# State-space stage: POOL instead of DVE adds the causal masks to the decay rows

## The chip, the cores and the metric

The kernel runs on one core of one Trainium2 chip. The metric is the device time of one execution in microseconds (us). Before the change the median of three runs is 1336.99 us (1334.86 to 1337.26).

## The reference, cut to what matters

The reference computes two layers of one transformer-like block and then one layer of a second block, in float32, for 256 tokens of width 1024. The change lies in the second block, in its state-space branch. That branch has 32 heads in 4 groups, runs once forward and once backward over the tokens, and adds the two:

```python
def segsum_exp(a_cs):
    diff = a_cs[..., :, None] - a_cs[..., None, :]
    mask = jnp.tril(jnp.ones((q, q), dtype=bool))
    return jnp.where(mask, jnp.exp(jnp.where(mask, diff, 0.0)), 0.0)
...
lmat = segsum_exp(a_cs)
cb = jnp.einsum('bclgn,bcsgn->bgcls', cc, bc)
y_diag = jnp.einsum('bgcls,bgrcls,bcsgrp->bclgrp', cb, lmat, xc)
```

So every output token needs, per head and direction, the exponential of a difference of cumulative decays for each source token, zero where the source lies on the wrong side, times a product `cb` that a group's heads share, and then a sum over source tokens. The kernel treats all 256 tokens as one chunk.

## The kernel before, in words

Each engine has a program of its own, written out in order; semaphores tie them together. There is no planner. Weights come as 1 MB panels through a ring of SBUF slots (`load`, line 343, on the sync queue). ACT copies a panel to a rounded high part (`split_hi`, line 409), DVE subtracts that to get the low part (`split_lo`, line 414), and PE runs three matmuls for each product (lines 419 to 421).

The state-space stage has 16 units e = 0 to 15: unit e = 2*hu + st is head group hu (4 heads) and source tile st (128 source tokens on the partitions). Unit e uses buffer e % 4. The buffer has a part `eb_far` (4 heads x 256 target tokens) and a part `eb_near` (4 heads x 128 target tokens, those of the source tile itself, in the other direction). What happens to a unit, in order:

- The sync queue fetches its cumulative decays from DRAM (`dscr`) with a broadcast to all partitions: two DMAs, far and near (`fetch`, line 1457). For e of 4 and more it waits until PE has used unit e - 4 (`e_used`). Units 0 and 1 are fetched during the convolution that precedes the stage, units 2 and 3 when the convolution is done.
- The masks: a constant of 0 or a large negative value is added to the 128 target tokens of the source tile, on far (line 1994) and on near (line 1995), each 4 heads x 128 = 512 columns. This is the function that moves.
- ACT takes the exponential with a bias per source token (`decay`, lines 1768 and 1769, eight instructions). These instructions wait for `e_mask`.
- DVE adds near to far (line 2004) and multiplies with `cb` (line 2005); the function is `weigh2`, called weighing below.
- PE multiplies with the inputs `xt` (line 1612). For st = 1 this ends the output of the head group, which DVE takes from PSUM (`take_y`, line 2013).

PE's program puts a weight panel of other projections between any two head groups, and at every second one `prepare` (lines 1581 and 1590), whose results ACT copies (lines 1751 to 1755). ACT's order for head group hu is: copy of a z panel (line 1778), decay 2*hu+2, for odd hu those copies, decay 2*hu+3, `split_hi`. DVE's order before the change is: weighing 2*hu, mask 2*hu+2, `split_lo`, weighing 2*hu+1, mask 2*hu+3, `take_y` of head group hu-1.

The stage before it is a depthwise convolution on DVE (line 1958, eight taps for a panel), interleaved with attention. There PE transposes softmax rows (line 1556) after DVE's copy of line 1975. POOL works early in the first block's two layers (a rope multiplication in line 429 and window sums in lines 441 to 454) and issues a few DMAs; its last instruction is the store of the decays to DRAM (line 1506).

Of the kernel before, what the change touches and what calls it, by code (L numbers as in the profile page):

```python
# [9 lines left out]
ALU = mybir.AluOpType  # L10
# [4 lines left out]
P = 128  # L15
# [24 lines left out]
C_ID, C_BD, C_ROT, C_ONE, C_COS, C_SIN, C_CCOS, C_CSIN, C_CAUS, C_CMPM, C_VALID, C_EPS, C_LEPS, C_MF, C_MB, C_SG, C_NM, C_RC, C_RM, CN = (  # L40
    0, 128, 256, 384, 512, 768, 1024, 1040, 1056, 1184, 1216, 1217, 1218, 1219, 1347, 1475, 1476, 1477, 2501, 2503)
# [55 lines left out]
def build(nc, a, out, layers=DEPTH):  # L97
    ctx = ExitStack()

    def sb(name, shape, dt=F32):  # L100
        return ctx.enter_context(nc.sbuf_tensor(name, shape, dt))

    def sem(name):
        return ctx.enter_context(nc.semaphore(name))

    with ctx:
# [17 lines left out]
        cst = sb("cst", [P, CN])  # L124
# [286 lines left out]
        def split_lo(dve, m, k):  # L411

            dve.wait_ge(hi_done, 4 * m + k + 1)
            nc.vector.tensor_tensor(w_lo(m, k), w_raw(m, k), w_hi[slot(k)][:, :].bitcast(F32),  # L414
                                    ALU.subtract).then_inc(lo_done, 1)
# [967 lines left out]
        db_ready = [sem(f"db_ready{i}") for i in range(4)]  # L1383
        e_mask = sem("e_mask")
# [46 lines left out]
        eb_far = [v[:, 0:4 * T].rearrange("p (h t) -> p h t", h=4) for v in eb]  # L1431
        eb_near = [v[:, 4 * T:6 * T].rearrange("p (h t) -> p h t", h=4) for v in eb]
# [61 lines left out]
        def pool_second(pool):  # L1494

            pool.wait_ge(x_ready, 16 * layers)
            pool.dma_start(lc2, a["lc2"]).then_inc(lc2_ready, 16)

            pool.wait_ge(x_ready, XR)
            pool.dma_start(dist.rearrange("p t a s -> p (t a s)"), a["dist"]).then_inc(dist_ready, 16)  # L1500
            for i in range(2):
                for c0 in (0, 258):
                    last = nc.gpsimd.memset(up[i][:, :, c0:c0 + 2], 0.0)
            last.then_inc(pads_ready, 1)
            pool.wait_ge(dt_done, 1)
            pool.dma_start(dscr, dw[5]).then_inc(d_stored, 16)


        def pe_second(pe):
# [362 lines left out]
        def dve_second(dve):  # L1872
# [111 lines left out]
                if i == 4:  # L1984
                    dt_bias()

            def mask(e):

                st = e % 2
                far, near = eb_far[e % 4][:, :, st * P:(st + 1) * P], eb_near[e % 4]  # L1990
                dve.wait_ge(db_ready[e % 4], 32 * (e // 4 + 1))
                mf, mb = [cst[:, c:c + P].unsqueeze(1).to_broadcast([P, 4, P]) for c in (C_MF, C_MB)]
                m_far, m_near = (mf, mb) if st == 0 else (mb, mf)
                nc.vector.tensor_tensor(far, far, m_far, ALU.add)
                nc.vector.tensor_tensor(near, near, m_near, ALU.add).then_inc(e_mask, 1)

            def weigh2(e):

                st, g = e % 2, e // 4
                if e % 4 == 0:  # L2000
                    dve.wait_ge(cb_done, g + 1)
                dve.wait_ge(e_exp, e + 1)
                own = eb_far[e % 4][:, :, st * P:(st + 1) * P]
                link(nc.vector.tensor_tensor(own, own, eb_near[e % 4], ALU.add))
                nc.vector.tensor_tensor(eb_far[e % 4], eb_far[e % 4], cb[:, g % 2, st, :].unsqueeze(1).to_broadcast([P, 4, T]), ALU.mult)\
                    .then_inc(e_mul, 1)

            def take_y(hu):

                dve.wait_ge(e_used, 2 * hu + 2)  # L2010
                for c in range(2):
                    b = 2 * hu + c
                    last = nc.vector.scalar_tensor_tensor(xb[:, b, :], xb[:, b, :], lc2[:, L2_DS + b:L2_DS + b + 1],
                                                          bank[hu % 4][:, c * T:(c + 1) * T], ALU.mult, ALU.add)
                last.then_inc(y_out, 1)


            mask(0)
            mask(1)
            for hu in range(8):  # L2020
                weigh2(2 * hu)
                if hu < 7:
                    mask(2 * hu + 2)
                if 0 < hu < 7:
                    split_lo(dve, M2, 24 + hu)
                weigh2(2 * hu + 1)
                if hu < 7:
                    mask(2 * hu + 3)
                if hu:
                    dve.wait_ge(xt_mm1, (hu - 1) // 2 + 1)  # L2030
                    take_y(hu - 1)
# [117 lines left out]
        @block.gpsimd  # L2149
        def _(pool):  # L2150
            link = Chain(pool, pool_links, 0)

            pool.dma_start(ccol[:, :], a["ccol"]).then_inc(c_loaded, 16)
            nc.gpsimd.memset(ub, 0.0)
            nc.gpsimd.memset(wb[0], 0.0)
            nc.gpsimd.memset(kbd[:, :, :], 0.0)
            nc.gpsimd.memset(hs[:, :, :, :], 0.0)
            nc.gpsimd.memset(k_lo[0].bitcast(F32), 0.0)
            link(nc.gpsimd.memset(wb[1], 0.0))
            for l in range(layers):  # L2160

                pool.wait_ge(x_ready, 16 * l + 8)
                pool.dma_start(lc[:, :], a["lcs"][l]).then_inc(lc_ready, 16)
                pool_rope(pool, l)
                pool_window(pool, l, link)
            pool_second(pool)
# [57 lines left out]
        @block.vector  # L2224
        def _(dve):
            link = Chain(dve, dve_links, DVE_LINKS)
            for kc in range(KC):

                dve.wait_ge(x_turned, kc // 2 * 2 + 2)
                nc.vector.tensor_copy(x[:, kc, :], bank[kc // 2][:, (kc % 2) * T:(kc % 2 + 1) * T]).then_inc(x_ready, 1)  # L2230
            dve.wait_ge(c_loaded, 16)

            dve.wait_ge(cact_ready, 1)

            for n, pair in enumerate((0, 2, 3)):
                for half in range(2):
                    dve_mod(dve, pair, first_sums[:, 2 * n:2 * n + 2, :], half)
                if pair == 2:
                    split_lo(dve, 0, 0)
                if pair == 0:  # L2240

                    dve.wait_ge(mod_used, 4)
                    dve.sem_inc(mod_used, 2)
                    dve.sem_inc(mod_links, 6)
            dve_modc(dve, modc_ready, 1, 48, ccol[:, 2 * KC:2 * KC + 16], 3)
            nc.vector.scalar_tensor_tensor(gcol[:, 0:KC], modc[:, 8:16], 1.0, ccol[:, KC:2 * KC], ALU.add, ALU.mult).then_inc(gcol_ready, 1)
            dve.wait_ge(gcol_ready, 1)
            split_lo(dve, 0, 1)
            for l in range(layers):
                link.layer(l)  # L2250
                dve_layer(dve, l, link, l + 1 < layers)
                link.end()
            dve_second(dve)
# [90 lines left out]
```

## Time and profile before

| what | value |
| --- | --- |
| median of three runs | 1336.99 us |
| profiled execution, span from first to last instruction | 1329.4 us |
| profiled execution's own time | not recorded apart from its span; the runs are some 7.6 us longer than the span |
| PE busy | 1241.3 us, 93% |
| DVE busy | 933.6 us, 70% |
| ACT busy | 620.7 us, 47% |
| POOL busy | 48.2 us, 4% |
| stage of the 16 units | 892 to 974 us of the span |
| mean granted PE clock | 0.966 of full |

Busy time is the sum over an engine's instructions, so it says how full the engine is, and not whether something waits for it. In the rows below a bracket at the end of a timeline row gives the idle time of that engine just before the instruction and the instruction that ended it.

### The profile page before, as it was taken

How to read it: one execution, taken by the hardware profiler on the slowest of the kernel's cores; microseconds unless marked ns; L12 is line 12 of the kernel's file. 1: busy time of each engine (PE TensorE's matmuls, PEld its weight loads, DVE VectorE, ACT ScalarE, POOL GpSimd, SP SyncE). 2: the span in 40 equal slices, each digit the busy share in tenths (PEclk: the TensorE clock that was granted, in tenths of full speed). 3: DMA queues.
4: the chain of work that ended last, by engine and by line, in shares of the span. 5: the costliest groups of instructions: out<-in, count | busy, mean ns of one | idle time of the engine just before them, and what ended most of it. 6: DMA issues, size and time to landing. Idle time of an engine off the chain costs nothing.

```text
span 1329.4 us, 21440 instructions
## 1 busy us (share of the span) xinstructions
PE 1241.3 (93%) x8834; PEld 1140.5 (86%) x8834; DVE 933.6 (70%) x1223; ACT 620.7 (47%) x828; POOL 48.2 (4%) x54
## 2 busy tenths in 40 slices
PE   6699999999999999999999998998889997999997
PEld 6688879998988888999998987886779986899996
DVE  5888787768879885855557469878865554755553
ACT  2444344444443624444444443488875523544432
POOL 1004000000000320000000000000000000000000
PEclk8799999999989999999999998999989988999999
DMA  9752366667666315455555532446644442455520
GB/s 379 300 228 96 130 250 242 234 255 282 246 242 246 135 64 201 159 187 179 181 219 207 190 127 95 158 162 228 224 177 148 175 159 95 159 191 189 181 105 32
DMA packets 43631, 247.84 MB, mean 186 GB/s; under 512 B 4160, under 2 KB 12368, under 8 KB 15520
## 3 DMA queue, kind: packets, MB, share of 16 engines
q1 hardware_dynamic: 43104, 244.57, 49.8%
q0 software_dynamic: 448, 2.14, 0.4%
q8 instruction: 59, 0.97, 0.3%
q14 instruction: 20, 0.16, 0.0%
HBM read 245.58 MB, written 1.11 MB: 186 GB/s over the span
## 4 chain that ended last, share of the span: by engine, by line
PE 70%; DVE 16%; DMA 7%; ACT 4%; issue 3%; SPq 0%; POOL 0%; DVEq 0%; ACTq 0%
PE bank L419 14%; PE bank L421 14%; PE bank L420 14%; PE bank L722 11%; PE bank L723 5%; DMA arena<-in_modw 5%; DVE ring_w L414 4%; PE bank L805 2%; DVE macc L1057 2%; DVE arena L1958 1%; PE bank L846 1%; DVE arena L1057 1%; ACT w_hi L409 1%; DMA arena<-dscr 1%; PE bank L514 1%
## 5 line engine op out<-in xcount | busy, mean ns | idle before, releaser
L414 DVE TENSOR_TENSOR ring_w<-raw,w_hi 128x2048 fp32r<-128x2048 f32 x170 | 389.4, 2294 | 159.3 <-ACT w_hi L409 158.6
L409 ACT ACTIVATE w_hi<-raw 128x2048 fp32r<-128x2048 f32 x170 | 323.9, 1909 | 139.7 <-PE bank L421 123.0
L722 PE MATMUL bank<-act,w_hi 128*128 128x512 f32 x768 | 281.8, 408 | 17.1 <-DVE arena L1340 5.9
L419 PE MATMUL bank<-act,w_hi 128*128 128x256 f32 x800 | 236.4, 295 | 8.8 <-DVE act L1078 7.2
L419 PE MATMUL bank<-ff_hi,w_hi 128*128 128x256 f32 (+1 forms) x816 | 230.9, 283 | 1.0 <-issue 1.0
L421 PE MATMUL bank<-ff_hi,ring_w 128*128 128x256 f32 (+1 forms) x816 | 231.3, 283 | 0.0
L420 PE MATMUL bank<-ff_lo,w_hi 128*128 128x256 f32 (+1 forms) x816 | 231.3, 283 | 0.0
L420 PE MATMUL bank<-act,w_hi 128*128 128x256 f32 x800 | 228.8, 286 | 0.0
L421 PE MATMUL bank<-act,ring_w 128*128 128x256 f32 x800 | 228.5, 286 | 0.0
L723 PE MATMUL bank<-act,ring_w 128*128 128x256 f32 x768 | 218.1, 284 | 0.0
L722 PEld LDWEIGHTS bank<-act,w_hi 128*128 128x128 f32 x768 | 146.5, 191 | 57.1 <-issue 10.9
L419 PEld LDWEIGHTS bank<-act,w_hi 128*128 128x128 f32 x800 | 155.5, 194 | 18.4 <-issue 16.6
L419 PEld LDWEIGHTS bank<-ff_hi,w_hi 128*128 128x128 f32 x816 | 156.0, 191 | 3.1 <-issue 1.1
L420 PEld LDWEIGHTS bank<-act,w_hi 128*128 128x128 f32 x800 | 156.2, 195 | 0.1
L420 PEld LDWEIGHTS bank<-ff_lo,w_hi 128*128 128x128 f32 x816 | 156.2, 191 | 0.0
L421 PEld LDWEIGHTS bank<-ff_hi,ring_w 128*128 128x128 f32 x816 | 156.2, 191 | 0.0
L421 PEld LDWEIGHTS bank<-act,ring_w 128*128 128x128 f32 x800 | 155.8, 195 | 0.0
L723 PEld LDWEIGHTS bank<-act,ring_w 128*128 128x128 f32 x768 | 148.5, 193 | 0.0
L1012 ACT ACTIVATE arena<-bank 128x256 f32<-128x256 f32 x96 | 36.6, 382 | 153.7 <-PE bank L723 153.3
L1057 DVE SCALAR_TENSOR_TENSOR macc<-arena,cact,macc 128x512 f32<-128x512 f32 x105 | 78.8, 751 | 3.3
L419 PE MATMUL bank<-mix_hi,w_hi 128*128 128x256 f32 x256 | 75.2, 294 | 3.2 <-DVE mix_lo L2104 3.2
L420 PE MATMUL bank<-mix_lo,w_hi 128*128 128x256 f32 x256 | 73.4, 287 | 0.0
(324 smaller groups left out, 1695.2 us busy)
## 6 DMA issues: line engine op xcount, KB each, us to landing
raw<-in_panels SPq DMA_DIRECT2D x170, 1024.0 KB, 4.8
arena<-in_modw SPq DMA_DIRECT2D x48, 1024.0 KB, 6.8
mixf<-dscr SPq DMA_DIRECT2D x8, 512.0 KB, 4.3
arena<-dscr SPq DMA_DIRECT2D x8, 512.0 KB, 4.9
mixf<-dscr SPq DMA_DIRECT2D x8, 256.0 KB, 5.7
arena<-dscr SPq DMA_DIRECT2D x8, 256.0 KB, 6.1
cst<-in_cst SPq DMA_DIRECT2D x1, 1251.5 KB, 7.8
arena<-in_x SPq DMA_DIRECT2D x1, 1024.0 KB, 5.1
```

Of the source, the lines that this page charges most:

```text
L409: nc.scalar.activation(w_hi[slot(k)][:, :], w_raw(m, k), ACT.Copy).then_inc(hi_done, 1)
L414: nc.vector.tensor_tensor(w_lo(m, k), w_raw(m, k), w_hi[slot(k)][:, :].bitcast(F32), ALU.subtract).then_inc(lo_done, 1)
L419: nc.tensor.matmul(o, wh, xh, start=start, stop=False, skip_group_check=skip)
L420: nc.tensor.matmul(o, wh, xl, start=False, stop=False, skip_group_check=skip)
L421: return nc.tensor.matmul(o, wl, xh, start=False, stop=stop, skip_group_check=skip)
L514: last = nc.tensor.matmul(bank[7][:, bass.ds(col + 2 * n + c, 1)], src[:, n, c * P:(c + 1) * P], ones[:, 0:1], start=True, stop=True)
L722: nc.tensor.matmul(bank[4 + c][:, :], wh[:, s:s + P], act2[:, kc, :, :], start=kc == 0, stop=False)
L723: last = nc.tensor.matmul(bank[4 + c][:, 0:T], wl[:, s:s + P], act_hi[:, kc, :], start=False, stop=kc == KC - 1)
L805: mm = lambda o, w, x, first=False, last=False: nc.tensor.matmul(o, w, x, start=first, stop=last, skip_group_check=True)
L846: last = nc.tensor.matmul(o[:, s:s + 65], pt[2 * g + br][:, c], vt[:, 0, 2 * br + g, :], start=True, stop=tt == 0)
L1012: nc.scalar.activation(fr[par][:, c * T:(c + 1) * T], bank[4 + c][:, T:2 * T], ACT.Copy).then_inc(ff_cross, 1)
L1057: ins = nc.vector.scalar_tensor_tensor(o, src, c, o, ALU.mult, ALU.add)
```

## The change

`mask` leaves DVE's program and becomes `pool_mask` in POOL's. POOL runs it for all 16 units in order, after its last DMA, each waiting for the unit's two fetches. The two additions, their operands and the semaphore `e_mask` that ACT waits for stay as they are. DVE's program keeps the order of all that is left.

```diff
@@ pool_second @@
             pool.dma_start(dscr, dw[5]).then_inc(d_stored, 16)
+            for e in range(16):
+                pool_mask(pool, e)
+
+        def pool_mask(pool, e):
+
+            st = e % 2
+            far, near = eb_far[e % 4][:, :, st * P:(st + 1) * P], eb_near[e % 4]
+            pool.wait_ge(db_ready[e % 4], 32 * (e // 4 + 1))
+            mf, mb = [cst[:, c:c + P].unsqueeze(1).to_broadcast([P, 4, P]) for c in (C_MF, C_MB)]
+            m_far, m_near = (mf, mb) if st == 0 else (mb, mf)
+            nc.gpsimd.tensor_tensor(far, far, m_far, ALU.add)
+            nc.gpsimd.tensor_tensor(near, near, m_near, ALU.add).then_inc(e_mask, 1)
@@ dve_second @@
-            def mask(e):
...
-            mask(0)
-            mask(1)
             for hu in range(8):
                 weigh2(2 * hu)
-                if hu < 7:
-                    mask(2 * hu + 2)
                 if 0 < hu < 7:
                     split_lo(dve, M2, 24 + hu)
                 weigh2(2 * hu + 1)
-                if hu < 7:
-                    mask(2 * hu + 3)
                 if hu:
```

## Rows read from the trace of the kernel before

**Rows 1.** The page, busy time of each engine: us, share of span, instructions.

```profile
PE 1241.3 (93%) x8834; PEld 1140.5 (86%) x8834; DVE 933.6 (70%) x1223; ACT 620.7 (47%) x828; POOL 48.2 (4%) x54
```

**Rows 2.** Waits, 885 to 985 us: who waited for whom, us in total, times, longest.

```profile
ACT arena L1768 <- DVE arena L1995: 11.5, 7, 2.4
PE bank L1612 <- DVE mixf L2005: 9.6, 4, 2.7
DVE arena L1994 <- DMA arena<-dscr: 7.8, 3, 2.8
```

**Rows 3.** Timeline of the sync queue: start us, us to issue, DMAs.

```profile
898.69 3.69 SPq L1457 DMA_DIRECT2D mixf<-dscr  x4
...
911.83 1.83 SPq L1457 DMA_DIRECT2D arena<-dscr  x4
...
934.17 1.82 SPq L1457 DMA_DIRECT2D arena<-dscr  x4
```

**Rows 4.** One beat: chain (first row), DVE timeline, ACT timeline; start us, us.

```profile
912.19 4.68 DMA arena<-dscr
...
916.89 0.69 DVE L1994 TENSOR_TENSOR arena<-arena,cst 128x512 f32<-128x512 f32 x1 [2.52 <-DMA arena<-dscr]
...
918.11 2.28 DVE L414 TENSOR_TENSOR ring_w<-raw,w_hi 128x2048 fp32r<-128x2048 f32 x1
...
922.17 0.68 DVE L1994 TENSOR_TENSOR arena<-arena,cst 128x512 f32<-128x512 f32 x1
...
914.54 1.90 ACT L409 ACTIVATE w_hi<-raw 128x2048 fp32r<-128x2048 f32 x1
...
918.23 0.51 ACT L1768 ACTIVATE arena<-arena 128x256 f32<-128x256 f32 x1 [1.30 <-DVE arena L1995]
...
923.49 0.51 ACT L1768 ACTIVATE arena<-arena 128x256 f32<-128x256 f32 x1 [2.39 <-DVE arena L1995]
...
926.28 1.90 ACT L409 ACTIVATE w_hi<-raw 128x2048 fp32r<-128x2048 f32 x1
...
931.81 0.60 ACT L1751 ACTIVATE arena<-bank 128x512 f32<-128x512 f32 x1 [0.39 <-PE bank L1581]
```

**Rows 5.** Stretches: us, busy (instructions) of each engine, PE clock, DMA share, GB/s.

```profile
956.00:974.20 18.20, 12.55 (x87) 8.60 (x83) 15.32 (x20) 14.59 (x29) 0.00 (x0) 0.81 0.67 260
974.20:1000.00 25.80, 25.80 (x205) 25.38 (x203) 15.53 (x11) 17.19 (x17) 0.00 (x0) 1.00 0.35 123
```

**Rows 6.** Line 1457, issue to landing: last two DMAs of units 7, then 1.

```profile
DMA to landing us min/median/max: 6.3/6.8/7.4
...
DMA to landing us min/median/max: 6.9/6.9/7.0
```

**Rows 7.** POOL timeline, then DVE timeline, where both work: start us, us.

```profile
87.58 1.51 POOL L429 TENSOR_TENSOR arena<-arena,cst 128x512 f32<-128x512 f32 x1 [0.45 <-PE bank L541]
...
116.39 2.66 POOL L445 TENSOR_TENSOR arena<-arena 128x256 f32<-128x256 f32 x1
...
129.88 1.04 POOL L450 TENSOR_TENSOR arena<-arena 128x512 f32<-128x512 f32 x1
...
87.96 1.67 DVE L1119 TENSOR_TENSOR arena<-arena 128x512 f32<-128x512 f32 x1
...
115.73 2.72 DVE L414 TENSOR_TENSOR ring_w<-raw,w_hi 128x2048 fp32r<-128x2048 f32 x1
...
130.97 0.56 DVE L1152 TENSOR_TENSOR arena<-bank,fac 128x384 f32<-128x384 f32 x1
```

**Rows 8.** Timelines of DVE, PE, DVE and ACT up to the first beat.

```profile
867.68 3.25 DVE L1958 SCALAR_TENSOR_TENSOR arena<-arena 128x256 f32<-128x256 f32 x8 [0.51 <-ACT arena L1718]
...
874.35 0.85 PE L1556 MATMUL bank<-cst,arena 128*128 128x128 f32 x6 [1.83 <-DVE arena L1975]
...
895.39 0.69 DVE L2004 TENSOR_TENSOR mixf<-mixf 128x512 f32<-128x512 f32 x1 [4.67 <-ACT mixf L1769]
...
906.71 0.50 ACT L1768 ACTIVATE mixf<-mixf,arena 128x256 f32<-128x256 f32 x1
```

More of the change, by code:

```diff
@@ L1985, in dve_second @@
                     dt_bias()
-            def mask(e):
[L1989 to L1995, printed above, removed]
             def weigh2(e):
```

## The prediction

> **What bounds the kernel now.** I read the page's busy shares, then the waits of the state-space stage, then each engine's order of work there. Over the whole span PE is busy 93%, DVE 70%, POOL 4% [rows 1]: POOL has the room for the masks. But a share over the span says nothing about one stage, and in 892 to 974 us PE does stand still. The waits there [rows 2] show a ring in which nobody is busy all the time: ACT's exponentials (line 1768) wait 11.5 us for DVE's second mask (line 1995), DVE's first mask (line 1994) waits 7.8 us for the broadcast rows from DRAM, PE's products with the decays (line 1612) wait 9.6 us for DVE's weighing (line 2005). The sync queue shows the ring's beat: the fetch of unit 6 goes out at 911.83, of unit 10 at 934.17 [rows 3], and of unit 14 at 955.81, so four units take 22.34 and 21.64 us. The reader is to see that each of these fetches waits for PE to finish with the buffer four units back.
>
> I follow one beat, times from t0 = 911.83 [rows 4]. The rows of unit 6 land at 916.87 (the chain's 912.19 + 4.68), t0 + 5.0. DVE's masks run from 916.89, and ACT's decay 6 starts at 918.23 (t0 + 6.4). ACT's decay 7 starts only at 923.49, after an idle 2.39 us: its mask stands behind DVE's split_lo 26 (918.11) and weighing 5, and starts at 922.17. From there ACT has work without a gap: decay 7 takes 926.28 - 923.49 = 2.79, the split and the z copy 2.27, decay 8 another 2.8, then come the copies that let PE go on (931.81, after 0.39 for PE), and 2.36 later is the next t0. **So the stage is paced by when decay 7 can start**, t0 + 11.66, and by ACT's run after it, 10.7 with the 0.39 in it. The same start is t0 + 11.46 in the second beat (945.63) and + 11.58 in the third (967.39); there are three such beats. Behind the stage PE is busy all 25.80 of 25.80 us [rows 5] and its later waits follow one another by dependence, so what the stage gains or loses stays till the end.
>
> **What is removed.** 32 mask additions of DVE, 0.68 us each at a spacing of 0.60 (917.50 - 916.89), 16 pairs of 1.2 = 19 us of DVE. Most of that is no gain of time: DVE's freed time lies where DVE then waits for ACT. What goes is the order "mask 7 behind weighing 5". Without DVE's queue, what is late next for decay 7 is the transfer: the last of the four DMAs of units 6 and 7 is issued at 913.2 and takes 7.4 [rows 6], landing at 920.6 = t0 + 8.8.
>
> **What is added on POOL.** 32 additions of 128x512. Nearest rows: one of that size, behind another, 1.04 us (the two start 1.12 apart), and line 429, in place with a broadcast operand like the mask, 1.51 [rows 7]; at 85.87, behind a wait and with only a PSUM-fed DVE instruction beside it, line 429 shows 1.26. I take 1.05 for an instruction and 2.2 for a pair, because 1.51 is explained below; the high end is 1.26 and 2.5. Lower than 1.04 no row of that size goes. Nothing else is queued on POOL then: its last instruction before is the DMA at 832.13. The new wait on db_ready stands at the head of POOL's queue alone. One semaphore step is moved from DVE to POOL; the row for POOL to DVE shows 0.10 us (line 429 from 85.87, 1.26 long, then line 1117 at 87.23), as between DVE and ACT.
>
> **What it does to DVE.** This is the term that decides. POOL and DVE hold each other up when both read two tensors of SBUF [rows 7]. DVE's line 1119 takes 1.67 at 87.96, beside POOL's addition of 87.58, and 0.69 at 434.77, with POOL idle; POOL's 1.51 there begins under DVE's line 1117, which ends at 87.92, and 1.51 less that 0.34 is 1.17. POOL's 256-column addition takes 2.66 at 116.39 under DVE's split (115.73, 2.72 where 2.28 is usual). Three line-1057 instructions take 3.16 at 112.65, where one has a mean of 0.75. So whoever has started finishes first, and the two then take turns, one instruction each. DVE's line 1152 with a PSUM operand keeps its 0.56 at 130.97 while POOL adds. In the stage, split_lo and both halves of the weighing read two SBUF tensors; take_y (PSUM) doesn't.
>
> The Trainium skill, "GPSIMD Engine Reference", section "Elementwise — side-by-side cycle accounting", speaks against the move by itself: it measures a two-tensor addition at 1.96 times DVE's time. On DVE's 0.68 that is an estimate of 1.34 us, where the row of this case has 1.04; by the rule each pair costs 0.6 more, and the whole sum would come to about 1349 us instead of the one below.
>
> **The sum, in three places.**
>
> (a) Entry. Masks 0 and 1 no longer wait for DVE's turn at 888 but run when their rows land: 858.3 + 6.2 = 864.5 and 859.8 + 6.9 = 866.7 [rows 6]. DVE's split holds till 862.90 + 2.28 = 865.2; mask 0 then takes to 867.3, mask 1 begins 867.4. DVE's convolution wants to start at 867.68 [rows 8], gets its first tap at 868.4, and its second waits for the last mask, to 869.9 (0.4 a tap): +0.7 and +1.1 = **+1.8**. DVE is on the chain here: PE stands idle 1.83 before 874.35 for DVE's line 1975 [rows 8], which is behind this convolution, and is full till the stage begins. Bounds 0 (no collision) and 2.2 (a whole pair in front of the taps). The two pairs taken from 888 to 891 give nothing back: decay 0 starts later, at 892.42, by ACT's copies and PE's transposes.
>
> (b) Ramp to the first beat. All is 1.8 later: decay 0 ends for weighing 0 at 895.39 + 1.8 = 897.2 [rows 8], unit 3's rows land at 896.8 (887.2 + 7.8 before). Mask 3 (896.9 to 898.0) is ahead of weighing 0, they take turns (weighing 0.65, mask 1.1, weighing 1.2), and weighing 0 ends at 900.95, where the shift alone would give 897.34 + 1.8 = 899.1. PE's unit 0 takes 1.1 behind it (897.6 to 898.69 before) and the fetch of unit 4 goes out at 902.05, where it was 898.69 [rows 3]. Unit 4's rows need 4.5 from there (899.1 + 4.1 - 898.69): 906.55. Mask 4's first half takes 906.7 to 907.8; ACT begins split_hi 25 at 904.43 + 1.8, less the 0.3 between decays 2 and 3 that mask 3's earlier end closes, and is done 1.8 later, 907.75, so DVE's split_lo 25 comes between the halves for 2.2, and mask 4 ends at 911.05. Decay 4 could have begun at 908.2. It began at 906.71 before [rows 8], 5.12 ahead of t0: 911.1 + 5.1 = 916.2, **+4.4 with (a) in it**. If mask 4's second half slips in ahead of the split, it is +2.2; that is the low end, and 4.4 + 4 x 0.2 the high one.
>
> (c) The beats. From t0: rows land + 5.05. split_lo 26 runs as soon as ACT's half of the split is done (914.54 + 1.8 before; 0.35 sooner, since decay 5 need not wait for its mask [rows 4]), + 4.2 to + 6.4. Mask 6 first half to 7.45, weighing 5 first half to 8.1, mask 6 second half to 9.2, weighing second half to 10.35, mask 7 (landed + 8.8) to 12.5. Decay 6 runs 9.2 to 12.0, **decay 7 starts at + 12.6** instead of + 11.66, 11.46 and 11.58. Beat 1: +0.94 less the 0.39 for which ACT waits for PE today = +0.5; beats 2 and 3: +1.1 and +1.0. In the other half of a beat (masks 8 and 9) mask 8 ends near t0 + 16.5 and ACT wants it at + 17.7: hidden, 1.2 to spare.
>
> Sum: 4.4 + 0.5 + 1.1 + 1.0 = **+7.0 us**. The profiled span is 1329.4, the median of the three runs 1337.0; the 7.6 between them lies around the span and is not touched. 1337.0 + 7.0 = **1344.0 us**.
>
> **The rivals.** First, not slower: POOL and DVE mostly miss each other. Then decay 7 is bound by its transfer, t0 + 8.8 + 2.2 = 11.0: 0.6, 0.4 and 0.5 gained, and 0.2 at mask 3, together -1.7: 1335.3. It decides if the POOL instruction in place finds the interface free at t0 + 5; for it speaks that POOL holds it 2.2 of 5.5 us a unit, against it that ACT starts split_lo just then in each beat. Even this best case is bounded by the landings, within 0.2% (2.7 us, about what these runs can tell from no change). Second, DVE keeps the interface over its back-to-back instructions and POOL gets it at the end of a burst: entry and ramp 0, but mask 6 starts after weighing 5 at + 8.3, ends + 10.5, decay 7 at + 13.3: 3 x 1.7 = +5.1, 1342.1. Against it: line 1119's 1.67. Third, a mask instruction of 1.26: four of them stand before decay 7, 3 x 0.8, one pair in (b) more, 0.8: +3.2, 1347.2. PE's longer waits could add a slower clock (0.81 of full in the last stretch of the stage [rows 5]), up to 1.5 more: 1349.
>
> **How the numbers follow.** Forecast with (b) at either end (1341 to 1345) 0.40; POOL at the end of bursts 0.12; slower masks or clock 0.18; misses, near 1335.3, 0.28, of which 0.12 end lower than -2.7 (PE's 2.7 us stalls of line 1612 go [rows 2], and with them the slower clock behind them); a mixture near +2, 0.02. The range 1334.5 to 1349 leaves out the lower part of the misses. Faster by over 0.2%: 0.12; within: 0.18; slower: 0.70.
>
> **What would show it.** Right: line 1958's taps after 867.7 longer by about 1.8 us and PE's idle before the transposes near 3.6; POOL's mask instructions in a mix of 1.05 and over 2 us; DVE's weighing halves of 1.1 to 2.3; the fetch of unit 6 near 916; beats of 22.8; decay 6 and 7 back to back but starting later. Wrong: mask instructions all at 1.05 with DVE's forms unchanged; beats under 21.6; or a stage that loses and a tail that gives it back.

## The result and the profile after

The changed kernel takes 1343.78 us (median of four runs, 1342.62 to 1346.91). In turns with it the kernel before took 1335.92; the ratio is 1.0068 (95% interval 1.0049 to 1.0088), slower by 9.1 us (6.5 to 11.8). The forecast was 1344.0, slower, in a range of 1334.5 to 1349.0. The time was met more closely than its terms were, as the comparison of the steps shows. The 7.0 us that the prediction added lie inside the interval of the 9.1, at its low side.

The page after, busy us of each engine (share of the span) and instructions, answers [rows 1]:

```profile
span 1340.8 us, 21440 instructions
PE 1245.3 (93%) x8834; PEld 1142.7 (85%) x8834; DVE 932.2 (70%) x1191; ACT 620.9 (46%) x828; POOL 101.6 (8%) x86
```

DVE lost 32 instructions of 0.68 us, 22 us of work, and its busy time fell by 1.4 us. The work left DVE's program and came back as time in which DVE's other instructions stood in front of a busy interface. POOL's 32 instructions added 53.4 us, 1.67 us each.

The sync queue after (start us, us to issue), for [rows 3]:

```profile
861.44 2.29 SPq L1457 DMA_DIRECT2D mixf<-dscr  x4
...
892.88 1.83 SPq L1457 DMA_DIRECT2D arena<-dscr  x4
...
919.45 2.63 SPq L1457 DMA_DIRECT2D arena<-dscr  x4
...
942.57 2.71 SPq L1457 DMA_DIRECT2D arena<-dscr  x4
...
965.77 2.71 SPq L1457 DMA_DIRECT2D arena<-dscr  x4
```

The first row is the fetch of units 0 and 1, the next of 2 and 3; the other three begin the beats. Beats are 23.12 and 23.20 us, where they were 22.34 and 21.64. I measure the stage from the first of these rows to DVE's double split behind the last unit (984.33 after, 972.95 before). That **stretch** is 122.89 us after and 115.05 before: +7.84. The spans differ by 11.4 us; 3.54 of that is already there at the first fetch (861.44 against 857.90), before POOL's first mask. The programs do the same work up to there, and in the experiments the same point lies anywhere from 857.1 to 863.6. Behind the stage nothing comes back: from the double split to the end it is 356.5 us in both.

Before the first beat, mask 4 on POOL and DVE's split_lo 25, after:

```profile
911.50 1.30 POOL L1517 TENSOR_TENSOR mixf<-mixf,cst 128x512 f32<-128x512 f32 x1 [6.90 <-DMA mixf<-dscr]
912.75 1.30 POOL L1518 TENSOR_TENSOR mixf<-mixf,cst 128x512 f32<-128x512 f32 x1
...
912.99 3.21 DVE L414 TENSOR_TENSOR ring_w<-raw,w_hi 128x2048 fp32r<-128x2048 f32 x1 [2.62 <-ACT w_hi L409]
```

Here both halves of the mask are done first and the split waits, 3.21 us instead of 2.29.

The entry, DVE's and PE's timelines after (start us, us; in brackets the idle time before), for [rows 8]:

```profile
871.23 5.27 DVE L1970 SCALAR_TENSOR_TENSOR arena<-arena 128x256 f32<-128x256 f32 x8 [0.51 <-ACT arena L1730]
...
879.91 1.08 PE L1568 MATMUL bank<-cst,arena 128*128 128x128 f32 x6 [3.85 <-DVE arena L1987]
```

The eight taps take 5.27 instead of 3.25 us, and PE's idle time before the transposes grows by the same 2.0, to 3.85. Then PE runs slower: its matmuls behind these transposes start 0.21 us apart for about 14 of them (881.00, 881.21, 881.43 and on to 883.77) and then 0.12 apart again, the lower and the higher of its two clock levels. The stretch table (us, busy and count of each engine, PE clock, DMA share, GB/s) shows it:

```profile
861.40:879.90 18.50, 14.65 (x113) 13.46 (x112) 16.74 (x28) 10.93 (x15) 5.80 (x4) 1.00 0.70 249
879.90:899.50 19.60, 19.28 (x132) 17.59 (x133) 11.35 (x20) 13.85 (x15) 1.24 (x1) 0.91 0.31 75
```

PE's busy time in the second row is 1.5 us more for the same 132 matmuls than in the matching stretch before (17.76 in 18.07 us, clock 1.00).

The first beat after, POOL, DVE and ACT, for [rows 4]:

```profile
924.81 2.41 POOL L1517 TENSOR_TENSOR arena<-arena,cst 128x512 f32<-128x512 f32 x1 [5.78 <-DMA arena<-dscr]
927.17 1.72 POOL L1518 TENSOR_TENSOR arena<-arena,cst 128x512 f32<-128x512 f32 x1
928.85 2.26 POOL L1517 TENSOR_TENSOR arena<-arena,cst 128x512 f32<-128x512 f32 x1
931.09 1.28 POOL L1518 TENSOR_TENSOR arena<-arena,cst 128x512 f32<-128x512 f32 x1
...
923.77 2.29 DVE L414 TENSOR_TENSOR ring_w<-raw,w_hi 128x2048 fp32r<-128x2048 f32 x1 [1.02 <-ACT w_hi L409]
925.98 1.78 DVE L2006 TENSOR_TENSOR mixf<-mixf 128x512 f32<-128x512 f32 x1
927.79 2.18 DVE L2007 TENSOR_TENSOR mixf<-mixf,arena 128x1024 f32<-128x1024 f32 x1
...
928.93 0.51 ACT L1780 ACTIVATE arena<-arena 128x256 f32<-128x256 f32 x1 [4.71 <-POOL arena L1518]
932.40 0.51 ACT L1780 ACTIVATE arena<-arena 128x256 f32<-128x256 f32 x1 [0.59 <-POOL arena L1518]
```

Read it from the top. The rows of unit 6 land at 924.81, t0 + 5.36, and POOL begins. But DVE's split_lo has run since 923.77, so the addition lasts 2.41. Then the two take turns: DVE's first weighing half is 1.78 instead of 0.68, POOL's next is 1.72, DVE's second half 2.18 instead of 1.22, POOL's third 2.26. Only the fourth, with DVE at take_y (PSUM), takes its own 1.28. ACT waits 4.71 us for decay 6 where it waited 1.30, and decay 7 starts at 932.40, t0 + 12.95 (t0 is the beat's fetch, 919.45), where it was t0 + 11.66.

### The profile page after: what moved, and what is told of

Read it like the earlier page. It is cut to its first block, busy times and chain, and to the rows that moved or that the text cites. A ratio compares the mean times of both kernels' runs of the same rounds, so it can differ in the third digit from the quotient of the medians.

```text
span 1340.8 us, 21440 instructions
## 1 busy us (share of the span) xinstructions
PE 1245.3 (93%) x8834; PEld 1142.7 (85%) x8834; DVE 932.2 (70%) x1191; ACT 620.9 (46%) x828; POOL 101.6 (8%) x86
## 4 chain that ended last, share of the span: by engine, by line
PE 70%; DVE 14%; DMA 7%; ACT 4%; issue 2%; POOL 2%; SPq 0%; POOLq 0%; DVEq 0%; ACTq 0%
PE bank L419 14%; PE bank L421 14%; PE bank L420 14%; PE bank L722 11%; PE bank L723 5%; DMA arena<-in_modw 5%; DVE ring_w L414 3%; PE bank L805 2%; DVE macc L1057 2%; DVE arena L1970 2%; PE bank L846 1%; DVE arena L1057 1%; DMA arena<-dscr 1%; ACT w_hi L409 1%; POOL arena L1517 1%
```

## The experiments

All ratios are against the kernel before, run in turns with it; its median was 1335.9 to 1337.1 us in these sessions. Signal only, write only and plain operands leave the masks out, half width leaves out half of them; their exponentials take a constant bias and scale 0, and last 0.51 and 0.39 us each as in the others. The stretch and the beats are read from each kernel's own profile. Lines of the changed programs shift by some numbers between kernels.

| kernel | ratio (95%) | stretch us | units 0/1 to 2/3 | beats us |
| --- | --- | --- | --- | --- |
| before | 1 | 115.05 | 27.91 | 22.34, 21.64 |
| before again | one run | 115.49 | 27.92 | 22.49, 21.90 |
| changed | 1.0068 (1.0049 to 1.0088) | 122.89 | 31.44 | 23.12, 23.20 |
| signal only | 0.9938 (0.9921 to 0.9954) | 107.47 | 27.92 | 20.09, 19.13 |
| write only | 1.0007 (0.9996 to 1.0019) | 119.75 | 29.42 | 23.59, 24.20 |
| first two on DVE | 1.0042 (1.0025 to 1.0059) | 121.87 | 27.92 | 22.99, 23.21 |
| beside | 1.0140 (1.0114 to 1.0167) | 136.86 | 31.53 | 28.30, 28.26 |
| half width | 0.9961 (0.9945 to 0.9976) | 113.30 | 28.16 | 21.19, 21.45 |
| weigh first | 0.9976 (0.9963 to 0.9989) | 115.59 | 27.92 | 22.18, 22.70 |
| plain operands | one run | 128.55 | 32.36 | 23.30, 24.32 |
| odd on POOL | 1.0052 (1.0035 to 1.0069) | 123.86 | 30.35 | 22.65, 24.57 |
| same tile | one run | 133.52 | 31.82 | 27.54, 26.25 |
| copies first | 1.0006 (0.9994 to 1.0018) | 119.42 | 27.91 | 24.07, 23.00 |
| both orders | 0.9941 (0.9927 to 0.9954) | 111.56 | 29.42 | 19.16, 19.18 |

The two measures don't agree to better than some 4 us, and not by chance in either direction: in all nine experiments that have a ratio the stretch stands 0.7 to 4.4 us higher against the kernel before than the ratio does (for write only +4.7 us of stretch, +0.9 us by the ratio; for weigh first +0.5 and -3.2). Both profiles of the kernel before come from runs some 5 us shorter than its timed ones. An estimate from these differences is that the stretch of its timed runs is some 3 us longer than 115.05; no profile of such a run exists. The ratios therefore carry the verdicts, and the stretches show where time went only to within these 3 us.

### Signal only: what the masks cost anywhere

```diff
-            nc.gpsimd.tensor_tensor(far, far, m_far, ALU.add)
-            nc.gpsimd.tensor_tensor(near, near, m_near, ALU.add).then_inc(e_mask, 1)
+            pool.sem_inc(e_mask, 1)
...
-                    nc.scalar.activation(eb_far[e % 4][:, h, :], eb_far[e % 4][:, h, :], ACT.Exp, bias=far)
...
+                    nc.scalar.activation(eb_far[e % 4][:, h, :], eb_far[e % 4][:, h, :], ACT.Exp, bias=cst[:, C_LEPS:C_LEPS + 1], scale=0.0)
```

> The changed kernel, but POOL only waits for a unit's rows and signals; the 32 additions are left out, and the exponentials read a constant bias and scale 0 so that they stay finite. Measured on the stretch from the fetch of unit 0 to DVE's double split behind the stage: 115.1 us in the kernel before (857.90 to 972.95), 122.9 in the changed one (861.44 to 984.33). Theory A (POOL's additions and their turns with DVE on the shared SBUF interface cost the time): the entry taps are back at 3.25 us for eight, the beat is set by the rows' landing, decay 7 starts near t0 + 8.9 and the beat is 19.2 us, so the stretch is about 107 us and the kernel 0.6% faster than the one before. Theory B (the order without the masks, that is PE's and the transfers' own pace, sets the beat): beats stay near 21.6 and the stretch near 115.

Measured: ratio 0.9938, stretch 107.47, taps 3.26. Theory A's numbers came out in the second beat (decay 7 at t0 + 8.8, beat 19.13) and nearly in the first (+ 9.9, 20.09); theory B's (beats of 21.6) did not. ACT's wait in a beat is now the rows' landing:

```profile
923.31 0.51 ACT L1779 ACTIVATE arena<-arena,cst 128x256 f32<-128x256 f32 x1 [1.63 <-POOLq L1517]
```

0.62% is thus what the masks cost on DVE, and 1.3% what they cost on POOL.

### Write only: POOL as long, but reading nothing

```diff
-            nc.gpsimd.tensor_tensor(far, far, m_far, ALU.add)
-            nc.gpsimd.tensor_tensor(near, near, m_near, ALU.add).then_inc(e_mask, 1)
+            nc.gpsimd.memset(eb_far[e % 4], 0.0)
+            nc.gpsimd.memset(near, 0.0)
+            if e:
+                pool.wait_ge(e_mask, e)
+            nc.gpsimd.memset(mixf[:, 12 * T:16 * T], 0.0).then_inc(e_mask, 1)
```

> As the signal-only kernel (masks left out, finite exponentials), but ahead of the signal POOL fills the unit's buffers and a spare area with zeros: three memsets, about 2.4 us a unit, which write SBUF and read nothing. It has the length of the mask pair without its reads. Theory A (the additions hurt by taking turns with DVE's two-tensor instructions): DVE's weighing halves are back at 0.68 and 1.22 us, the entry taps at 3.25, decay 7 starts near t0 + 11.4, beats 21.6, the stretch 115 us (as before the change), 0% against the kernel before. Theory B (only POOL's duration counts, whoever else runs): the same as the changed kernel, stretch 122.9, beats 23.1. A price in between gives the shares.

Measured: 1.0007. POOL takes 2.3 us a unit, and DVE doesn't notice. POOL and DVE at the same time:

```profile
917.92 0.96 POOL L1517 MEMSET arena<- 128x1024 f32 x1 [7.45 <-DMA arena<-dscr]
918.82 0.52 POOL L1518 MEMSET arena<- 128x512 f32 x1
...
916.24 2.29 DVE L414 TENSOR_TENSOR ring_w<-raw,w_hi 128x2048 fp32r<-128x2048 f32 x1 [2.83 <-ACT w_hi L409]
918.45 0.69 DVE L2009 TENSOR_TENSOR mixf<-mixf 128x512 f32<-128x512 f32 x1
```

The weighing half has its 0.69 under a memset of 0.52, where it has 1.78 beside an addition. The Trainium skill, "SBUF — State Buffer", section "Who interferes with whom", has this rule: a DVE instruction with two SBUF inputs contends with a GpSimd instruction that reads SBUF, and not with one that only writes it. The runs agree on both halves (1.78 beside an addition, 0.69 beside a memset; all 16 weighings of this kernel keep 0.68 to 0.69 and 1.22 to 1.23). By the ratios the 1.3% that the masks cost on POOL fall into two nearly equal parts: POOL's length in ACT's path costs what DVE's masks did (1.0007), and the turns cost the other 0.61% (1.0068 against 1.0007). Some of the 0.61 is length, since three memsets take 2.3 us and an undisturbed pair of additions 2.5; an estimate from the 0.69% that 2.3 us cost is 0.07%. By the stretch the turns are less: 3.1 us of 15.4. That the turns cost something is shown here and in the beside kernel; how much of the 1.3% is theirs is not settled. The profile of this kernel fits less well than its ratio. I expected decay 7 at t0 + 11.4 and beats of 21.6; it starts at 924.12, t0 + 12.06, and beats are 23.6 and 24.2 with a PE clock of 0.92 and 0.85. Its stretch of 119.75 would say +0.35%.

### First two on DVE: the entry alone

```diff
-            for e in range(16):
+            pool.wait_ge(e_mask, 2)
+            for e in range(2, 16):
                 pool_mask(pool, e)
```

with the masks of units 0 and 1 at their old place in DVE's program.

> The changed kernel with the masks of units 0 and 1 given back to DVE at their old place; POOL starts with unit 2. Theory: the entry cost goes whole, 2.0 us in the convolution's taps and 1.5 us that PE then runs at half clock behind its 3.85 us of idle time: the stretch is 122.9 - 3.5 = 119.4 us, the taps 3.25, PE's idle before the transposes 1.83. Rival (the entry delay is absorbed later, the beats carry all): stretch 122 to 123.

Measured: 1.0042, the entry back at 27.92 (taps 3.25, PE's idle time 1.84). So the 2.0 us of the taps belong to the collision, and the 1.5 of the slower clock went with them here. But the stretch is 121.87 and not 119.4: 2.6 us came back in the ramp, from the fetch of unit 2 to that of unit 6 (29.19 us, 26.57 in the changed kernel). POOL's mask 4 there:

```profile
908.29 1.28 POOL L1518 TENSOR_TENSOR mixf<-mixf,cst 128x512 f32<-128x512 f32 x1 [7.18 <-DMA mixf<-dscr]
909.54 3.33 POOL L1519 TENSOR_TENSOR mixf<-mixf,cst 128x512 f32<-128x512 f32 x1
...
908.93 2.79 DVE L414 TENSOR_TENSOR ring_w<-raw,w_hi 128x2048 fp32r<-128x2048 f32 x1 [2.62 <-ACT w_hi L409]
```

The second half has DVE's split_lo 25 in front of it. That is the collision that the prediction had put there; in the changed kernel mask 4 ran undisturbed (911.50 to 914.05) and the split waited for it. In the changed kernel the split was ready 0.24 us behind the mask's second half, here 0.61 ahead of it; the two ramps differ by 2.6 us. The timed runs show no such loss: the ratio fell from 1.0068 to 1.0042, 3.5 us, which is the whole entry, though the two intervals overlap. Whether the timed runs of this kernel have the collision in the ramp isn't known.

### Beside: the turns without the dependence

```diff
+            for e in range(16):
+                pool.wait_ge(db_ready[e % 4], 32 * (e // 4 + 1))
...
+                same = cst[:, C_COS:C_COS + 4 * P].rearrange("p (h t) -> p h t", h=4)
+                for i, m in enumerate((mf, mb)):
...
+                    last = nc.gpsimd.tensor_tensor(spare[i], same, m, ALU.add)
```

in the kernel before; nothing on the way of a unit waits for these additions.

> The kernel before, its masks on DVE as they were, and beside them POOL runs two additions of the mask's shape for each unit on a spare area when the unit's rows land; nothing waits for them. Theory A (taking turns on the shared interface): DVE is delayed by up to 1.25 us at each of its two-tensor instructions that meets one, the entry costs 3.5, each beat about 2, the stretch 123 to 126 us, 0.6 to 0.8% slower than before. Theory B (the masks on POOL hurt because ACT waits for them, the engines don't disturb each other): stretch 115, no change.

Measured: 1.0140, stretch 136.86. The direction is theory A's and its size was under-estimated: beats grew by 6, not 2 us. DVE's masks, weighing and split all take turns:

```profile
928.37 3.38 DVE L414 TENSOR_TENSOR ring_w<-raw,w_hi 128x2048 fp32r<-128x2048 f32 x1
931.67 1.75 DVE L2015 TENSOR_TENSOR mixf<-mixf 128x512 f32<-128x512 f32 x1
933.46 2.17 DVE L2016 TENSOR_TENSOR mixf<-mixf,arena 128x1024 f32<-128x1024 f32 x1
935.56 1.76 DVE L2005 TENSOR_TENSOR arena<-arena,cst 128x512 f32<-128x512 f32 x1
937.24 1.77 DVE L2006 TENSOR_TENSOR arena<-arena,cst 128x512 f32<-128x512 f32 x1
```

Five instructions in a row pay 1.1 us each (at 0.95 for the larger half). So additions that nobody waits for cost 1.4%. That is more than those of the change; here DVE has its own masks to do as well, the last two of the five rows.

### Half width and odd units: how the cost goes with length and number

> The changed kernel with each mask addition on half the columns (4 x 64 instead of 4 x 128; the other half of the masks is left out, and the exponentials read a constant bias and scale 0). POOL's addition should take about 0.65 to 0.7 us instead of 1.28. Theory A (POOL's own length counts four times ahead of decay 7, between DVE's instructions): mask 6 still starts behind split_lo at t0 + 6.5, decay 7 starts near t0 + 11.0 instead of + 12.95, entry taps 4.4 us instead of 5.27, ratio to the kernel before 1.000 to 1.003. Theory B (each meeting costs a fixed wait for DVE's whole instruction, whatever POOL's length): ratio stays at 1.006 or more.

Measured: 0.9961, faster than before, outside what either theory gave. An undisturbed addition of POOL:

```profile
895.11 0.74 POOL L1518 TENSOR_TENSOR arena<-arena,cst 128x256 f32<-128x256 f32 x1 [23.18 <-DMA arena<-dscr]
```

Decay 6 starts at 923.68 (t0 + 8.25) and decay 7 right behind it at 926.46, t0 + 11.0 as expected; the taps take 3.50 and not 4.4, since POOL is nearly done (871.93) when they begin (871.49). Theory B falls: length counts. My 1.000 to 1.003 did not follow from my own numbers: a decay 7 at + 11.0 is 0.6 earlier than in the kernel before, and the beats are shorter for it (21.19 and 21.45).

> Half of the change: POOL adds the masks of the odd units (7, 9, ...), DVE those of the even units at their old place in its order. Everything is computed. Theory A (turns): mask 6 as before, at t0 + 5.0 to 6.3, decay 6 at + 6.4, then split_lo, weighing 5 and mask 7 take turns from + 8.8: decay 7 near + 13.0, beats 22.8 to 23.2, entry taps 4.1 to 4.4, ratio 1.004 to 1.007: half of the change costs nearly all. Theory B (the cost goes by the number of additions on POOL): ratio 1.002 to 1.004.

Measured: 1.0052, taps 4.41. Half of the masks on POOL cost three quarters of the whole. Decay 7 starts at 929.04, t0 + 12.5, where + 13.0 was expected, and the beats are 22.65 and 24.57, expected 22.8 to 23.2; PE's clock was 0.93 in the second. Theory A's ratio holds. Theory B's range goes up to 1.004, inside the interval, whose lower end is 1.0035, so that this run alone would not settle it.

### Plain operands and same tile: why 1.28 and not 1.04

> The changed kernel, but the second operand of both POOL additions is a plain block of 512 constants instead of a mask row broadcast over the heads, and near is read and written as one flat run of 512 (masks left out, finite exponentials). It asks why the additions take 1.28 us undisturbed where two of the same size in the first block take 1.04. If the broadcast costs it, both fall to 1.04; if the split into 4 runs does, only near falls; if neither, both stay at 1.28 and it is another property of those two (they are not in place).

> The kernel before with POOL's additions beside it on a spare area, as in the beside kernel, but both inputs from one place: in the first addition of a unit the second input is the first shifted by 4 columns (as in the window sums of the first block, 1.04 us), in the second addition both inputs are the same columns. In the beside kernel the inputs lay apart and a pair took 2.5 us undisturbed. If the place of the inputs makes 1.04 into 1.28, an undisturbed pair takes about 2.1 us; if not, 2.5.

With plain operands the undisturbed additions stay at 1.28 and 1.29 us: neither the broadcast nor the runs matter.

```profile
897.62 1.28 POOL L1519 TENSOR_TENSOR arena<-arena,cst 128x512 f32<-128x512 f32 x1 [25.16 <-DMA arena<-dscr]
898.87 1.29 POOL L1520 TENSOR_TENSOR arena<-arena,cst 128x512 f32<-128x512 f32 x1
```
 With both inputs shifted by 4 columns, or the same, an undisturbed pair takes 2.04; with inputs apart, in the beside kernel, 2.53. First the same-tile, then the beside kernel:

```profile
895.50 2.04 POOL L1517 TENSOR_TENSOR mixf<-cst 128x512 f32<-128x512 f32 x2 [25.70 <-DMA arena<-dscr]
```

```profile
898.69 2.53 POOL L1516 TENSOR_TENSOR mixf<-cst 128x512 f32<-128x512 f32 x2 [23.88 <-DMA arena<-dscr]
```

So the row of 1.04 [rows 7] was fast because its inputs were two windows on the same columns, and was the wrong row for the mask. The other pairs of both kernels met DVE and took 2.5 to 5.0 us. How far apart the inputs have to lie, and what in POOL makes the difference, was not tried.

### Before again

> The kernel before, unchanged, for a second profile: the first one came from a run of 1330.69 us, some 5 us under the median of its runs. Theory: the stage's beats vary with the clock granted to PE: in a run near the median the beats of 22.34 and 21.64 us, or the entry of 27.91, are 1 to 2 us longer where PE works at the lower level for part of a panel. Rival: the stretch is again 115.1 us and the 5 us lie in the first 850 us.

Measured: 1331.39, stretch 115.49, beats 22.49 and 21.90. The run itself was again a short one, where the timed runs of the same kernel in the same session took 1335.0 to 1339.0. So neither the theory (slower beats in a typical run) nor the rival was tested. Where those 5 us lie isn't seen in either profile, but other kernels' profiles show that both places can hold them: the stretch begins anywhere from 857.1 to 863.6, and both orders, whose program is that of the kernel before up to the fetch of unit 2, has an entry of 29.42 instead of 27.91.

### Weigh first, copies first, both orders: a version that beats both

The beat's account says that decay 7 waits in DVE's queue behind weighing 5, and that this can be had without POOL, by order alone:

```diff
             for hu in range(8):
+                first = hu in (2, 4, 6)
                 weigh2(2 * hu)
+                if first:
+                    weigh2(2 * hu + 1)
                 if hu < 7:
                     mask(2 * hu + 2)
                 if 0 < hu < 7:
                     split_lo(dve, M2, 24 + hu)
-                weigh2(2 * hu + 1)
+                if not first:
+                    weigh2(2 * hu + 1)
```

> The kernel before, masks on DVE, with one change of DVE's order at head groups 2, 4 and 6: both weighings, then mask 6, split_lo, mask 7 (instead of weighing 4, mask 6, split_lo, weighing 5, mask 7). Everything is computed. Theory: the beat is set by when decay 7 can start. Exponential 5 is done at t0 + 2.7, so weighing 5 runs while the rows of unit 6 still travel; mask 6 at + 5.0, split_lo 6.3 to 8.5, mask 7 at + 8.8 when its rows land, decay 7 at + 10.1 instead of + 11.6; PE's unit 5 follows unit 4 without the 2.7 us of idle time. Beats 20.3 instead of 21.6 to 22.3, three of them: -4 to -5 us, ratio 0.996 to 0.997. Rival (the beat is set by the landings and ACT's work, and the order doesn't matter): ratio 1.000.

Measured: 0.9976, less gain than the 0.996 to 0.997 expected. Decay 7 starts at t0 + 10.1 (923.56 - 913.44) and PE's stall before unit 5 is gone, both as expected, but the beats of the profile are 22.18 and 22.70 and not 20.3:

```profile
923.56 0.51 ACT L1768 ACTIVATE arena<-arena 128x256 f32<-128x256 f32 x1 [0.67 <-DVE arena L1995]
```

PE's idle time has moved into its preparation, where it waits for ACT's copies behind decay 8, and its next matmuls run at the lower clock:

```profile
932.55 1.11 PE L1590 MATMUL bank<-cst,arena 128*128 128x128 f32 x4 [3.23 <-ACT arena L1751]
```

So ACT's order had to change with it:

```diff
-                if hu < 7:
-                    decay(2 * hu + 2)
                 if hu % 2 and hu < 7:
...
                     copies(hu // 2 + 1)
                 if hu < 7:
+                    decay(2 * hu + 2)
                     decay(2 * hu + 3)
```

> The kernel before with ACT's order alone changed: the copies for PE's next group ahead of decay 8, 12 and so on. Everything is computed. Theory: PE reaches the preparation at t0 + 19.0 because its unit 5 waits for DVE (2.7 us) and its clock falls, and ACT is free at + 16.2, so ACT would wait for PE and decay 8 start 5 us later than it does now: beats 21.4 to 22.4, ratio 0.999 to 1.004; the two orders are worth their gain only together. Rival: the copies' place alone makes the gain, ratio 0.995 or less.

> The kernel before, masks on DVE, with two changes of order, everything computed: DVE does both weighings of a head group ahead of its masks and split_lo (head groups 1 to 7), and ACT does the copies for PE's next group ahead of decay 8 instead of behind it. The weigh-first kernel showed why it needs both: its PE then stood idle 3.2 to 4.2 us inside the preparation for ACT's copies (line 1751). Theory: PE reaches the preparation at t0 + 15.3, ACT is free at + 15.2, so the next beat begins near + 17.7 to 18.5, and ACT's own work (17.6 us a beat) becomes the bound: three beats 9 to 11 us shorter, ratio 0.992 to 0.994. Rival (the rows' landing holds the next beat): decay 8 or 10 waits, beats 20 to 21, ratio 0.996.

ACT's order alone gives nothing (1.0006); its beats of 24.07 and 23.00 are longer than the 21.4 to 22.4 expected. Both together, with DVE's order changed at head groups 1 to 7 and not at three of them only, give 0.9941, 7.1 us between the medians, and the kernel is faster than the one before and the changed one, with no work left out. PE in a beat of that kernel:

```profile
922.52 1.95 PE L1612 MATMUL bank<-mixf,arena 128*64 128x256 f32 x16
930.25 1.03 PE L1581 MATMUL bank<-arena 128*128 128x256 f32 x4
931.12 0.60 PE L1590 MATMUL bank<-cst,arena 128*128 128x128 f32 x4
933.28 0.66 PE L1590 MATMUL bank<-cst,arena 128*128 128x128 f32 x4 [1.57 <-ACT arena L1751]
933.87 1.95 PE L1612 MATMUL bank<-arena 128*64 128x256 f32 x16
```

Units 4 and 5 run as one block (922.52, 16 matmuls), the wait for ACT is 1.57. Beats are 19.16 and 19.18, not quite the 17.7 to 18.5 expected: decay 6 and 7 still wait 0.94 and 0.52 us for their masks (924.18 and 927.58). Of the 9 to 11 us expected, 7 came; the ratio is at the small end of the gain that the theory gave. The gain is more than that of the two single changes together (0.9976 and 1.0006); that the four further head groups add nothing of it by themselves was not tried.

## Why the prediction came out, and where its steps did not

**What bounds the stage**: right. The stage is paced by the start of decay 7 and ACT's run behind it. In both beats of the changed kernel, signal only, first two on DVE, half width and beside, the next fetch goes out 10.15 to 10.34 us behind that start, wherever the start lies (+ 8.8 in signal only, + 18.1 in beside). It does not hold in every kernel. In write only it is 11.5 and 13.1 us at a PE clock of 0.92 and 0.85, and in weigh first 12.1 and 12.8: once decay 7 is early, PE's wait for the copies can take its place.

**Turns on the shared interface**: right in kind. It is the term that decides by the ratios of write only (writes without reads, 1.0007, no slower than before) and beside (reads without dependence, 1.0140). Its size in the first beat was right as well: from the end of split_lo 26 to the end of weighing 5 the two additions of mask 6 and the two weighing halves took 3.91 us together, predicted 3.95. The order, one instruction each, is seen in the first beat above and in the five rows of beside. The rival in which POOL gets in only behind a burst falls: weighing halves of 1.78 and 2.18 can't be had without turns. The rival in which the two miss each other falls too: decay 7 starts later than before (+ 12.95 against + 11.66), not at its old place.

**Length of POOL's addition**: mis-sized. I took 1.05, the rows of 1.04 at the wrong inputs, and called 1.26 the high end; it is 1.28. The trace before had the answer in line 429, which is in place and has a broadcast operand like the mask: six rows with a median of 1.29, of which I used two. One that no DVE instruction with two SBUF inputs met:

```profile
101.94 1.29 POOL L429 TENSOR_TENSOR arena<-arena,cst 128x512 f32<-128x512 f32 x1 [12.85 <-PE bank L541]
```

The third rival, whose price this is, was right about the length, but its 1347.2 charged it at all four additions before decay 7. In the first beat the two between DVE's instructions took 1.16 and 1.13 us of their own, and only the pair of mask 7 was longer, 2.40 against 2.15. Measured is 1.28 over 0.68, 1.9 times DVE's. The Trainium skill, "GPSIMD Engine Reference", section "Elementwise — side-by-side cycle accounting", has the ratio as 1.96, which gives an estimate of 1.34 and is nearer than my row for inputs that lie apart.

**(a) Entry**, +1.8 predicted, +3.53 measured, outside the bounds of 0 to 2.2 given for it. The taps' delay was near (2.02). Left out of this term was the clock, which stood only in the third rival, at up to 1.5 us: PE's idle time of 3.85 us was followed by matmuls at the lower level, 1.5 us. In write only and in both orders the same 1.5 us appear (29.42 instead of 27.91) behind PE's usual 1.84 us of idle time, so that the longer idle time isn't the only way to it, and how much of the 1.5 is the change's stays open between runs. First two on DVE had it back at 27.92.

**(b) Ramp**, +2.6 predicted, +0.55 measured. The step that failed is the choice between two outcomes: split_lo 25 did not come between the halves of mask 4. The prediction had named the other outcome (+2.2 in all) as its low end. With first two on DVE, and with plain operands, it fell as predicted.

**(c) Beats**, 22.8 predicted, 23.12 and 23.20 measured. Decay 7 came at + 12.95 in place of + 12.6. In the first beat 0.2 of that is split_lo 26, which ended at + 6.6 and not + 6.4, and most of the rest the longer pair of mask 7. Against before the beats cost +0.78 and +1.56 (0.5 and 1.1 predicted), the last stretch +1.42 (1.0).

Sum: 3.53 + 0.55 + 0.78 + 1.56 + 1.42 = 7.84 us, where 7.0 was predicted. The misses are +1.7 at the entry, -2.1 in the ramp and +1.2 in the beats; the first two nearly cancelled. The mechanism was right and its small terms were not, and part of the closeness of 1343.78 to 1344.0 is luck. All these differences are taken against the profile of the kernel before, whose stretch may be some 3 us short.

**The base**: wrong in kind. I laid 7.6 us around the span. The changed kernel's profiled run took 1342.62 us for a span of 1340.8, so 1.8 lie around it; the kernel before was profiled in a run of 1330.69, some 5 us faster than its timed ones.

## What to carry to other kernels

POOL at 8% busy is not free help for DVE: an addition there that reads SBUF stops each DVE instruction with two SBUF inputs that it meets, and is stopped by it, for the whole instruction. As a first estimate count POOL's time twice, in its own chain and in DVE's, unless it only writes or DVE reads PSUM. Take POOL's price from a row whose inputs lie as yours do. Before work is moved to another engine, look whether the wait comes from the order within a queue; here two changes of order gave 0.6%, and the move to the idle engine cost 0.7%. When one wait in a ring goes, read the next profile for the wait that took its place before judging the change.

## What the runs showed of the hardware that I had not expected

- The time of a POOL addition goes by where its inputs lie: 1.02 us for 512 columns with both inputs on the same or nearly the same columns, 1.28 with inputs apart, with or without a broadcast.
- PE's clock falls behind some idle times and not behind others of the same length. Idle times of 1.83 and 1.85 us before the same transposes were followed by the lower level in write only and both orders, and the same 1.83 and 1.84 were not in four other experiments and both profiles of the kernel before. Where it fell at the entry, the entry is 1.3 us (odd on POOL) to 2.7 us (same tile) longer than the longer idle time explains. The cause was not found. In both orders:

```profile
876.38 0.95 PE L1556 MATMUL bank<-cst,arena 128*128 128x128 f32 x6 [1.85 <-DVE arena L1974]
```

- Profiled executions of the kernel before took 1330.69 and 1331.39 us, its timed ones 1334.1 to 1339.8; the changed kernel was profiled at 1342.62 and its other runs took 1343.7 to 1346.9. A difference of profiles (11.4 us of span) is therefore not the difference of times (9.1), and the ratio has to come from the timed runs.
